# Retention gates of all four heads by half-size products, with the next head's q and k placed around scores and mix

**Trace summary.** The page is one execution under the profiler, slowest core; times in us unless marked ns, Lnnn a source line. Parts: engine busy times, 40 slices in busy tenths (PEclk is TensorE's granted clock), DMA queues, the critical chain, the costliest instruction groups (busy, mean ns, idle before and its releaser), DMA issues.

```text
span 1238.0 us, 18364 instructions
## 1 busy us (share of the span) xinstructions
PE 1200.3 (97%) x7621; PEld 1053.8 (85%) x7621; DVE 911.8 (74%) x1055; ACT 561.8 (45%) x742; POOL 64.4 (5%) x84
## 2 busy tenths in 40 slices
PE   3889999999999999999999999999999999999997
PEld 3778889889988998888888887888889899988986
DVE  8996778568856868886776768755487578857866
ACT  6555465335532544755452443323354235532543
POOL 5950000000000000000000000000000000000000
PEclk9999999999999999999999999999999999999999
DMA  5653242323333326043042221224323333333321
GB/s 119 157 102 128 70 130 73 119 86 103 103 110 95 103 77 227 20 136 116 21 144 77 85 95 43 68 72 123 102 78 103 103 102 103 103 102 101 96 77 68
DMA packets 161426, 122.02 MB, mean 99 GB/s; under 512 B 6120, under 2 KB 151584, under 8 KB 161312
## 3 DMA queue, kind: packets, MB, share of 16 engines
q1 hardware_dynamic: 159680, 118.24, 31.3%
q10 hardware_dynamic: 1664, 2.62, 1.0%
HBM read 114.29 MB, written 2.10 MB: 94 GB/s over the span
## 4 chain that ended last, share of the span: by engine, by line
PE 90%; DVE 3%; POOL 3%; ACT 1%; ACTq 1%; issue 1%; DMA 0%; DVEq 0%; SPq 0%; POOLq 0%
PE bank L964 16%; PE bank L966 16%; PE bank L965 16%; PE bank L1021 9%; PE bank L1020 9%; PE bank L1019 9%; PE bank L1153 3%; PE bank L1155 3%; PE bank L1154 3%; ACTq L616 1%; PE bank L1202 1%; PE bank L1201 1%; PE bank L1200 1%; PE bank L860 1%; POOL s_pool_tmp L2720 1%
## 5 line engine op out<-in xcount | busy, mean ns | idle before, releaser
L1307 ACT ACTIVATE w_hi<-w_raw 128x2048 fp32r<-128x2048 f32 (+2 forms) x65 | 119.2, 1834 | 144.1 <-PE bank L966 123.3
L964 PE MATMUL bank<-u_hi,w_hi 128*128 128x512 f32 x416 | 163.3, 392 | 1.2 <-DVE tmp L1877 1.0
L966 PE MATMUL bank<-u_hi,w_lo 128*128 128x512 f32 x416 | 161.9, 389 | 0.0
L965 PE MATMUL bank<-u_lo,w_hi 128*128 128x512 f32 x416 | 161.9, 389 | 0.0
L1877 DVE TENSOR_TENSOR tmp<-bank,tmp 128x512 f32<-128x512 f32 (+2 forms) x118 | 77.0, 658 | 86.9 <-PE bank L966 54.2
L1019 PE MATMUL bank<-s_hi,w_hi 128*128 128x256 f32 x408 | 115.5, 283 | 0.0
L1020 PE MATMUL bank<-s_lo,w_hi 128*128 128x256 f32 x408 | 115.5, 283 | 0.0
L1021 PE MATMUL bank<-s_hi,w_lo 128*128 128x256 f32 x408 | 115.5, 283 | 0.0
L964 PE MATMUL bank<-hid_hi,w_hi 128*128 128x512 f32 x288 | 112.9, 392 | 0.9 <-issue 0.5
L965 PE MATMUL bank<-hid_lo,w_hi 128*128 128x512 f32 x288 | 112.2, 389 | 0.0
L966 PE MATMUL bank<-hid_hi,w_lo 128*128 128x512 f32 x288 | 112.1, 389 | 0.0
(11 more groups left out here) (318 smaller groups left out, 2927.8 us busy)
## 6 DMA issues: line engine op xcount, KB each, us to landing
w_raw<-in_ffn_w_up_dram SPq DMA_DIRECT2D x44, 512.0 KB, 3.7
w_raw<-in_ffn_w_gate_dram SPq DMA_DIRECT2D x44, 512.0 KB, 4.8
w_raw<-in_ffn_w_down_dram SPq DMA_DIRECT2D x16, 1024.0 KB, 4.9
w_raw<-in_ret_w_qkvg_dram SPq DMA_DIRECT2D x15, 1024.0 KB, 5.0
w_raw<-in_ret_w_o_dram SPq DMA_DIRECT2D x7, 1024.0 KB, 5.4
w_raw<-in_ffn_w_down_dram SPq DMA_DIRECT2D x8, 768.0 KB, 4.3
w_raw<-in_s_glu_w_dram SPq DMA_DIRECT2D x4, 1024.0 KB, 5.0
qk<-in_ret_w_qkvg_dram SPq DMA_DIRECT2D x3, 1024.0 KB, 5.1
```

Of the source, the lines that this page charges most:

```text
L964: pe.matmul(o, w_hi[w][:, w_cols], hi, start=first, stop=False)
L965: pe.matmul(o, w_hi[w][:, w_cols], lo, start=False, stop=False)
L966: return pe.matmul(o, w_lo[w][:, w_cols], hi, start=False, stop=end)
L1307: return act.activation(o, i, ACT.Copy, scale=scale)
```

**Starting point.**

| what | before |
|---|---|
| median of 3 runs | 1239.82 us (1239.45 to 1240.18) |
| the profiled execution's own time | 1239.76 us |
| its span | 1238.0 us |
| TensorE (PE) busy | 1200.3 us, 97% of the span |
| VectorE (DVE) busy | 911.8 us, 74% |
| ScalarE (ACT) busy | 561.8 us, 45% |
| stretch 626 to 670 us (head 0): PE, DVE, ACT busy | 43.80, 34.73, 18.35 of 44.00 us |
| stretch 741 to 776 us (scores and mix of head 2): PE, DVE, ACT busy | 32.99, 29.89, 12.77 of 35.00 us |
| loads of 1 MB of `ret_w_qkvg` into `w_raw` | 5.0 us from issue to landing, median of 15 |
| granted TensorE clock | 0.997 of full speed |

**Computes.**

```python
def retention_mixer(u, w_qkvg, gn_w, w_o):          # u: 512 x 1024
    proj = u @ w_qkvg                                # q, k: 4 heads x 256; v, g: 4 heads x 512
    q, k, v, g = split(proj)
    q, k = rotary(q), rotary(k)
    scores = (q @ k.T) * decay                       # block-causal, per head, 512 x 512
    o = scores @ v
    o = (o - mean(o)) * rsqrt(var(o) + eps) * gn_w   # per head, over its 512 columns
    return (silu(g) * o) @ w_o
```

**Change tried.** A fourth pass of `v_block` takes over the gates of heads 0 and 1. The passes now run: values of heads 2 and 3 (copied out to main memory, `spill`), values of heads 0 and 1, gates of heads 0 and 1 (into the place that was copied out), gates of heads 2 and 3. `load_back(h)` brings the values of heads 2 and 3 back into the place of the gates of heads 0 and 1, once these are used; it stands in the same queue as the weight loads. All 16 tiles of gates go through `Silu` in one stretch after head 0's values. The four `g` units are gone; the q and k of the next head stand where they stood, and `turned(h - 1)` follows `scores(h)` directly for heads 1 and 2. All heads multiply by the gate inside `normed`, and the scaling by 1/deviation goes from VectorE to ScalarE (`gated_scaled`). The order of the calls on each engine follows. In the pieces below, lines that were removed are shown for TensorE's order and left out elsewhere.

```diff
+V_PASSES = 4
+RET_PRE = [5, 5, 4, 5, 5, 4, 8, 8]
 RET_SIGNALLED = [1, 0, 0, 1, 0, 0, 0, 0]
 RET_UNITS = ["q0", "k0"] + [f"{name}.{p}" for p in range(V_PASSES) for name in V_BLOCKS]
-RET_UNITS += ["g01.0", "g23.0", "q1", "k1", "g01.1", "g23.1", "q2", "k2", "q3", "k3"]
-RET_UNITS += ["o01.a", "o2.a", "o3.a", "o01.b", "o23.b", "o4", "o5", "o6", "o7"]
+RET_UNITS += ["q1", "k1", "q2", "k2", "q3", "k3", "o01.a", "o23.a", "o01.b", "o23.b", "o4", "o5", "o6", "o7"]
+PASS_COLS = [2 * D + 2 * VD, 2 * D, 4 * D, 4 * D + 2 * VD]
 V_LOADLESS = [sum(name[0] in "BT" for name in RET_UNITS[s::2]) for s in range(2)]
 WO_BANK = [4, 5, 6, 7]
 
...
@@ -453,7 +450,10 @@
         b22, t1 = w_raw[:, 0, :], w_raw[:, 1, :]
         def v_place(p, i):
...
+            return (v_raw[:, 8 + i, :], v_raw[:, i, :], v_raw[:, 8 + i, :], g_raw[:, 8 + i, :])[p]
+
+        def gated(h, t):
+            return v_raw[:, 8 + 4 * h + t, :] if h < 2 else g_raw[:, 4 * h + t, :]
         v_weights = {"B11": b11, "B12": b12, "B21": b21, "B22": b22, "T1": t1, "T2": b11, "T3": b12, "T4": b21}
...
                     sp.wait_ge(vt_ready, before + made)
                     load_v(p, name)
+                if p == 1:
+                    for t in range(2):
+                        for b in (V_X[t], V_Y[t], V_Z[t]):
+                            sp.wait_ge(bank_free[b], v_free(b, 1))
+                        sp.wait_ge(bank_free[V_W[t]], v_free(V_W[t], 2))
+                    sp.dma_start(spill, v_raw[:, 8:16, :]).then_inc(v_spilled, 16)
             def load_ret(name, src, tiles, cols):
                 s, pair = ret_unit(name)
                 load_unit(s, pair, src, tiles, cols)
...
+            def load_back(h):
+                for t in range(TT):
+                    sp.wait_ge(bank_free[t], ret_free(t, MIXED_FREE[h - 2]) + 1)
+                sp.dma_start(v_raw[:, 4 * h:4 * h + 4, :], spill[:, 4 * h - 8:4 * h - 4, :]).then_inc(v_back, 16)
+
+            def load_qk(part, h):
+                at = D * part + HD * h
+                load_ret("qk"[part] + str(h), ret_v[:, :, at:at + HD], KT, HD)
             def load_decay(h):
                 if h:
@@ -743,18 +751,20 @@
                     sp.wait_ge(rope_ready, 2)
                 sp.dma_start(decay, decay_in[:, SEQ * h:SEQ * h + SEQ]).then_inc(decay_loaded, 16)
...
+            load_qk(0, 1)
+            load_qk(1, 1)
             load_decay(0)
...
+            load_qk(0, 2)
+            load_qk(1, 2)
             load_decay(1)
...
+            load_back(2)
+            load_qk(0, 3)
             load_decay(2)
...
+            load_qk(1, 3)
+            load_back(3)
             load_ret("o01.a", wo_v[:, 0:KT, 0:2 * P], KT, 2 * P)
             load_decay(3)
...
+            load_ret("o23.a", wo_v[:, 0:KT, 2 * P:4 * P], KT, 2 * P)
             load_ret("o01.b", wo_v[:, KT:2 * KT, 0:2 * P], KT, 2 * P)
             load_ret("o23.b", wo_v[:, KT:2 * KT, 2 * P:4 * P], KT, 2 * P)
...
@@ -1229,30 +1238,23 @@
             for p in range(V_PASSES):
                 for name in V_BLOCKS:
                     v_block(p, name)
-            for h in range(2):
-                if h:
-                    of_two("q1", [4, 5], QK_FILL[1])
-                    of_two("k1", [6, 7], QK_FILL[1])
-                    turned(0)
-                of_two(f"g01.{h}", [4, 5], G_FILL[h])
+            of_two("q1", [4, 5], QK_FILL[1])
+            scores(0)
+            of_two("k1", [6, 7], QK_FILL[1])
+            mixed(0)
+            for h in range(1, H - 1):
+                of_two(f"q{h + 1}", [4, 5], QK_FILL[h + 1])
                 scores(h)
-                of_two(f"g23.{h}", [6, 7], G_FILL[h])
+                turned(h - 1)
+                of_two(f"k{h + 1}", [6, 7], QK_FILL[h + 1])
                 mixed(h)
-            of_two("q2", [4, 5], QK_FILL[2])
-            turned(1)
-            of_two("k2", [6, 7], QK_FILL[2])
-            of_two("q3", [4, 5], QK_FILL[3])
-            scores(2)
-            of_two("k3", [6, 7], QK_FILL[3])
-            mixed(2)
             wo_open("o01.a", (0, 1), 0)
             wo_part("o01.a", (0, 1), range(0, 8)).then_inc(w_used[ret_unit("o01.a")[0]], 1)
             scores(3)
-            wo_open("o2.a", (2,), 0)
-            wo_part("o2.a", (2,), range(0, 8)).then_inc(w_used[ret_unit("o2.a")[0]], 1)
+            wo_open("o23.a", (2, 3), 0)
+            wo_part("o23.a", (2,), range(0, 8))
             turned(2)
-            wo_open("o3.a", (3,), 0)
-            wo_part("o3.a", (3,), range(0, 8)).then_inc(w_used[ret_unit("o3.a")[0]], 1)
+            wo_part("o23.a", (3,), range(0, 8)).then_inc(w_used[ret_unit("o23.a")[0]], 1)
             mixed(3)
             wo_open("o01.b", (), 0)
             wo_part("o01.b", (0, 1), range(8, 12), 8)
...
             def silu_late(h):
                 for t in range(2):
                     for b in (V_X[t], V_Y[t], V_Z[t]):
...
+                        act.wait_ge(bank_free[b], v_free(b, 3 + h // 2))
+                    act.wait_ge(bank_free[V_W[t]], v_free(V_W[t], 2 * (3 + h // 2)))
                 for t in range(TT):
...
+                    g = gated(h, t)
                     act.activation(g, g, ACT.Silu, scale=rs_col[:, t:t + 1]).then_inc(gate_ready, 1)
             def deviation(h):
                 act.wait_ge(var_ready, h + 1)
                 act.activation(o_std[:, :], moments[:, :, 1], ACT.Sqrt, bias=eps[:, :]).then_inc(std_ready, 1)
+            def gated_scaled(h):
+                act.wait_ge(ret_step, h * 5 + 5)
+                for it in range(TT):
+                    act.wait_ge(bank_free[it], ret_free(it, MIXED_FREE[h]) + 1)
+                    act.activation(o_norm[:, it, :], o_norm[:, it, :], ACT.Copy,
+                                   scale=o_rstd[:, it:it + 1]).then_inc(o_ready, 1)
+
             def turned_high(h):
                 for m in range(4):
...
+            split_unit("k1")
+            for h in range(H):
+                silu_late(h)
+            split_unit("q2")
             scores_high(0)
...
+            for h in range(H - 1):
+                q_high(h + 1)
+                split_unit(("k2", "k3", "o23.a")[h])
+                k_high(h + 1)
+                deviation(h)
+                gated_scaled(h)
+                split_unit(("q3", "o01.a", "o01.b")[h])
+                scores_high(h + 1)
+                if h < 2:
+                    turned_high(h)
+                    values_high(h + 1)
+                else:
+                    values_high(h + 1)
+                    turned_high(h)
             split_unit("o23.b")
             deviation(3)
+            gated_scaled(3)
             turned_high(3)
...
@@ -2561,52 +2530,23 @@
                 for it in range(TT):
                     last = dve.bn_aggr(moments[:, it, :], stats[:, it, :])
                 last.then_inc(var_ready, 1)
...
+                dve.wait_ge(var_ready, h + 1)
+                dve.wait_ge(gate_ready, FT + 4 * h + TT)
+                for it in range(TT):
+                    dve.scalar_tensor_tensor(out=o_norm[:, it, :], in0=bank[it][:, :], scalar=moments[:, it, 0:1],
+                                             in1=gated(h, it), op0=ALU.subtract,
+                                             op1=ALU.mult).then_inc(bank_free[it], 1)
                 dve.wait_ge(std_ready, h + 1)
                 dve.reciprocal(o_rstd[:, :], o_std[:, :]).then_inc(ret_step, 1)
...
             def turned_out(h):
...
+                for m in range(4):
                     dve.wait_ge(ret_hi_ready, h * 4 + (m + 1))
...
+                    dve.scalar_tensor_tensor(out=tile(y_lo, h * 4 + m), in0=bank[m][:, :],
+                                             scalar=vecs[:, V_GN + 4 * h + m:V_GN + 4 * h + m + 1],
+                                             in1=tile(y_hi, h * 4 + m).bitcast(F32), op0=ALU.mult,
+                                             op1=ALU.subtract).then_inc(ret_split, 1)
...
@@ -2614,57 +2554,44 @@
             rotate(0, 1)
             rotated_low(0, 0)
             rotated_low(0, 1)
...
             values_low(0)
...
+            split_unit("k1")
             scores_out(0)
             scores_low(0)
...
             rotate(1, 0)
...
+            split_unit("q2")
             rotated_low(1, 0)
             rotate(1, 1)
+            split_unit("k2")
             rotated_low(1, 1)
...
+            normed(0)
+            split_unit("q3")
             scores_out(1)
             scores_low(1)
...
+            turned_out(0)
+            values_low(1)
             rotate(2, 0)
             rotated_low(2, 0)
+            rotate(2, 1)
+            split_unit("k3")
+            rotated_low(2, 1)
+            normed(1)
+            split_unit("o01.a")
+            scores_out(2)
+            scores_low(2)
+            turned_out(1)
             values_low(2)
...
             rotate(3, 0)
             rotated_low(3, 0)
             rotate(3, 1)
...
+            split_unit("o23.a")
             rotated_low(3, 1)
             normed(2)
...
```

(152 more changed lines are left out.)

111 lines of the change are left out of this document (21 added, 90 removed).

**Outcome.** Slower: a run takes 1.3% more time than it did.

The changed kernel takes 1256.19 us (1254.96 to 1256.27, 4 runs), beside 1239.71 us for the kernel before in the same comparison: a ratio of 1.0133, 95% interval 1.012 to 1.0146. It is 16.5 us slower. The forecast was 1252 us with 1242 to 1261.

The account below looks back on a forecast made before the run. The prediction took TensorE to bound the stage and summed 1239.8 - 5.4 - 2 + 3 + 1 + 10 + 5.5 to about 1252 us, range 1242 to 1261 with 8 in 10, and chance 0.83 of slower.

Parts of the forecast that it names:

- 24 matmuls fewer: Four gate units of 48 matmuls become one pass of 168; at 0.227 us each, 5.4 us less.
- idle time around head 2 gone: TensorE's 2 us of idle time around head 2 may also go, entered as -2 us.
- start of head 0's mix held by the Silu stretch: Silu of 16 gate tiles ahead of head 0's scores' high part; mix 0 starts about 659.3, not 655.9: about 3 us.
- a term for which the forecast names no wait: A +1 us entry in the forecast's sum, given without any place or explanation.
- wait before the transposes of head 0: turned(0) waits for scores_out(1), behind q3's weight split and its late load: a 9 to 12 us stall, summed as 10.
- wait before the transposes of head 1: The same order repeats with o01.a behind load_back(3): about 5 to 6 us, summed as 5.5.
- The bottleneck: TensorE bounds the stage, busy 43.80 of 44.00 us around head 0, so only matmuls removed and waits added count.
- the copy to main memory to hide under a pass: Copying values out hides under a pass, with no term in the sum.
- The chain before the transposes: From mix 0's start: VectorE and gating 21 us, transfers land about 27 to 30, scores_out done 33 to 35.

**Why the prediction was right, and the term that was missing from its sum.**

The main cause of the slowdown is one chain that occurs twice: the transposes of the head before reuse the banks of the scores and stood directly behind them in TensorE's order, VectorE was to empty those banks only after splitting a block of weights, and the load of that block stood in the queue behind a copy that waited for the gating of the head before. It cost 15.9 us of TensorE's time in two waits (11.4 and 4.5), and a half-speed clock after each. The forecast had named this chain and both waits (10 and 5.5 us) and said 1252 us, 12 us slower; the kernel took 1256.19 us, 16.5 us slower than before. With both loads put ahead of the copies and the banks emptied ahead of the split, nothing else touched, the kernel took 1235.97 us in place of 1256.19, beside 1239.94 for the kernel before in that comparison.

Point by point, as forecast and as measured:

| term | forecast us | measured us |
|---|---|---|
| 24 matmuls fewer | -5.4 | -5.4 (7597 and 7621 matmuls, 0.227 us each) |
| idle time around head 2 gone | -2 | -2.0 |
| start of head 0's mix held by the Silu stretch | +3 | +2.4 |
| a term for which the forecast names no wait | +1 | +1.2 in two waits that it does not name (0.8 at the product of k1, 0.4 at the banks of scores 1) |
| wait before the transposes of head 0 | +10 | +11.4 |
| wait before the transposes of head 1 | +5.5 | +4.5 |
| half-speed clock after the two waits | none | +5.5 |
| sum | +12 | +17.6, with 16.5 in the times |

- The bottleneck. The forecast took TensorE to have almost no idle time in this stage, so that removed matmuls count in full and each new wait does too. It also took the copy to main memory to hide under a pass, and it did: TensorE was busy for all of the 140 us from 500 to 640, in which it was issued (553.1). With the two waits before the transposes taken away, the same passes make the kernel 4.0 us faster than before.
- The Silu stretch. The forecast had the gates' Silu in one piece hold the first mix by 3 us. Sixteen tiles took 10.0 us and the high part of the scores came behind them. With the Silu moved behind that high part, the wait of 2.4 us disappeared and the kernel took 1251.58 us, beside 1238.83 for the kernel before in that comparison. The 0.8 us at the product of k1 stayed.
- The chain before the transposes, counted from the start of head 0's mix (696.1 in the trace). The gating was forecast to end at 21 us and ended at 20.2, the load at 27 to 30 and it landed at 29.0, the banks at 33 to 35 and the transposes began at 33.8. The order of calls on four engines and the durations of the trace before were enough for that.
- Both parts of the chain had to be undone. With only the loads moved the kernel took 1246.76 us, with 5.6 us of waits left before the transposes; with only the order on VectorE changed 1247.1 us, since the late weights then held the mixes, 7.7 us in all.
- The step that was mis-sized: the sum took TensorE to work at full speed behind the waits. The granted clock was 0.50 of full in 730 to 735 us and 0.58 in 772 to 777 us; the 16 transposes took 4.05 us and not 1.91, twice, and the products behind them 0.7 and 0.5 us longer: 2 x 2.14 + 1.2 = 5.5 us, about the 5.4 us by which TensorE's busy time did not fall. With 24 needless matmuls put into the second wait the clock stayed at 1.00 there and the same transposes took 1.9 us. This term is larger than the 4.4 us by which the forecast of the difference was low; the others (+1.4 and -1.0 at the two waits, -0.6 at the Silu, +0.2 at the unnamed term) cancel, and the rest is the 1.1 us of the last point.
- The 5.5 us are a sum along TensorE's time, not what a faster clock would give back. With 48 needless matmuls in the first wait and 19 in the second TensorE was 2.2 us ahead after the first, but the second transposes began only 0.5 us earlier, and the kernel took 1256.8 us.
- The 1.1 us between the sum and the times lie ahead of head 0's scores: in the first 640 us TensorE was idle for 28.8 us before and for 27.5 in the changed kernel, for a reason that stays open.

The Trainium skill, "TensorE: Matmul & The Clock Gate", section "What's actually happening", says that the array gets either all clock pulses or half of them, by how busy TensorE has been lately. By that rule the trace agrees: 1.00 in the stretches without waits, 0.50 in the one behind the long wait, and 1.00 there once the wait was filled with matmuls.

The Trainium skill, "DMA: Bandwidth & Descriptors", section "Queues, rings and completion order", says that each DMA engine takes the descriptors of one queue in ring order. By that rule the trace agrees: the copy back landed 5.0 us after its issue, and q3's load, issued 0.4 us behind it, 8.3 us after its own (716.8 to 725.1), beside a median of 5.0 us for these loads in the kernel before. It started late as well as slowly: in the kernel with the loads moved it was issued at 703.9.

**What to carry to other kernels.**

When a change takes filler work away from between dependent steps, follow each wait through all queues, that of the DMA issues too: a load is as late as the latest wait of anything ahead of it in its queue. Put what frees a bank ahead of what only prepares later work, and a transfer that waits for a late event behind those that need not wait. After the sum of the waits, allow for the half-speed clock behind the long ones: here 2.9 us behind 11.4 and 2.6 us behind 4.5.

**What was not expected of the hardware.**

- Short waits can be followed by the half-speed clock too. With the loads moved, a wait of 1.2 us was followed by transposes of 4.0 us. With only VectorE's order changed, waits of 2.0 and 1.3 us before the mixes of heads 2 and 3 were not (7.1 us each). The same wait of 2.4 us before the mix of head 0 gave a mix of 7.05 us in the trace of the changed kernel and of 8.7 us in five others (all those that still had this wait). What decides between them stays open.
- The slow clock behind the first wait cost next to nothing on its own. Taking it away, by 48 needless matmuls in that wait, put TensorE 2.2 us ahead and left the total where it was (1256.8 and 1256.19 us), as the next wait was set by other engines.
